# Order of the denominator transfers in a neighbourhood attention, and the place of one weight load

## The diff under test

In the loop over the heads on SyncE's queue, the order was: gather of head h, table of head h+3 (later sequences), spread of head h-1, store of head h, store of a table (first sequence); the spread of the last head followed the loop. It is now: gather, store and spread of head h, table of head h+3, store of a table. On GpSimd's queue, the load of w_v of branch A (1,024 KB in SBUF, cast from float32) followed the multiplication of head 2; it now follows that of head 6.

```diff
@@ pool_att_b @@
         pool_att(pool, s, h)
         if h == 0:
             pool_wqk_a(pool, 1)
-        if h == 2:
+        if h == 6:
             pool.dma_start(out=wv[1][:], in_=wqkv_d.ap()[1][:, 0:4096]).then_inc(s_wv[1], 16)
         if s == 0 and h == 6:
             pool_late(pool, 7)
@@ sp_tables @@
         for h in range(8):
             sp_den_gather(sp, s, h)
+            sp_den_store(sp, s, h)
+            sp_den_spread(sp, s, h)
             if s and h + 3 < 8:
                 sp_table(sp, s, h + 3)
-            if h:
-                sp_den_spread(sp, s, h - 1)
-            sp_den_store(sp, s, h)
             if s == 0 and 1 <= h and h + 2 < 8:
                 sp_table_store(sp, h + 2)
-        sp_den_spread(sp, s, 7)
```

## The computation

```python
qg = q.reshape(B, rows, ncb, NA_COL_BLOCK, H, dh)        # a grid of 32 rows x 64 columns, 8 heads of 64
s = jnp.einsum("bnqhd,binkhd->bhnqik", qr, kr, ...) * scale + bias[None]
s = jnp.where(col_ok[None, None, :, :, None, :], s, NEG_INF)     # window of 8 x 16 around each token
p = jax.nn.softmax(s.reshape(B, H, ncb, NA_COL_BLOCK, kh * NA_COL_SPAN), axis=-1)
return jnp.einsum("bnqik,binkhd->bnqhd", p, vr)
...
ya = _dilated_mixture_attention(qa, ka, va)              # branch A
yb = _neighbourhood_attention(qb, kb, vb, rpb)           # branch B
merged = jax.nn.sigmoid(ga) * (ya @ w_branch_a) + jax.nn.sigmoid(gb) * (yb @ w_branch_b)
out = merged @ w_out                                     # then a ConvFFN
```

## Baseline

| | us |
|---|---|
| median of 3 runs | 3305.89 (3303.05 to 3306.18) |
| profiled execution, its own time | 3298.46 |
| its span on the slowest core (core 1) | 3296.9 |
| spans of the eight cores | 3281.0 to 3296.9 |
| TensorE busy | 3101.4 (94%) |
| VectorE busy | 1806.6 (55%) |
| ScalarE busy | 1447.9 (44%) |
| GpSimd busy | 713.9 (22%) |
| TensorE's share of the chain that ended last | 72% |
| DMA's share of that chain | 13% |

### One profiled run, no edit

The page is one execution under the profiler, slowest core; times in us unless marked ns, Lnnn a source line. Parts: engine busy times, 40 slices in busy tenths (PEclk is TensorE's granted clock), DMA queues, the critical chain, the costliest instruction groups (busy, mean ns, idle before and its releaser), DMA issues.

```text
span 3296.9 us, 52756 instructions; the slowest of 8 cores (3281.0 to 3296.9 us)
## 1 busy us (share of the span) xinstructions
PE 3101.4 (94%) x18692; PEld 1605.0 (49%) x18692; DVE 1806.6 (55%) x2431; ACT 1447.9 (44%) x1946; POOL 713.9 (22%) x454
## 2 busy tenths in 40 slices
PE   2878899989999999999998999999998999899999
PEld 1444584444444445467444444444547644444444
DVE  3422345667776643245567777564233457777732
ACT  3443473344444325467334444332636533444421
POOL 0223220013332011322002333101223101233300
PEclk9989999999999999999999999999999999999999
DMA  7884655442424783346444241576524634342142
GB/s 171 174 163 108 137 106 133 92 116 38 90 39 90 210 216 98 84 111 120 118 93 100 45 84 33 136 215 176 119 75 109 153 71 106 68 77 52 26 128 103
DMA packets 234638, 361.14 MB, mean 110 GB/s; under 512 B 163968, under 2 KB 176784, under 8 KB 227344
## 3 DMA queue, kind: packets, MB, share of 16 engines
q1 hardware_dynamic: 213072, 240.59, 26.7%
q0 software_dynamic: 20736, 116.04, 20.2%
q10 hardware_dynamic: 576, 1.12, 0.1%
HBM read 373.71 MB, written 76.75 MB: 137 GB/s over the span
## 4 chain that ended last, share of the span: by engine, by line
PE 72%; DMA 13%; DVE 5%; ACT 4%; issue 3%; POOL 1%; SPq 0%; DVEq 0%; ACTq 0%; POOLq 0%
PE ps L740 26%; PE ps L584 10%; PE ps L710 10%; PE ps L703 5%; DMA x_next<-x 5%; PE ps L688 4%; PE ps L776 4%; PE ps L611 3%; PE ps L641 3%; PE ps L613 3%; PE ps L572 3%; DMA stat<-sums 1%; DVE ps L1069 1%; DMA w_ada<-w_ada 1%; ACT squares L822 1%
## 5 line engine op out<-in xcount | busy, mean ns | idle before, releaser
L740 PE MATMUL ps<-hT,w_up 128*128 128x512 bf16 x4224 | 918.1, 380 | 12.3 <-DVE t_val L1260 8.1
L740 PEld LDWEIGHTS ps<-hT,w_up 128*128 128x128 bf16 x4224 | 413.2, 98 | 511.7 <-issue 19.0
L867 ACT ACTIVATE exp<-ps 128x1024 bf16<-128x1024 f32 (+7 forms) x432 | 381.7, 890 | 184.3 <-PE ps L613 163.5
L1260 DVE SCALAR_TENSOR_TENSOR t_val<-ps,spt,t_val 128x384 f32<-128x384 f32 (+3 forms) x528 | 359.9, 744 | 175.1 <-ACT t_val L967 168.2
L1313 POOL TENSOR_TENSOR gT<-t_gate,t_val 128x1024 bf16<-128x1024 f32 x132 | 308.5, 2353 | 435.1 <-DVE t_gate L1260 402.0
L776 PE MATMUL ps<-w_down,gT 128*128 128x512 bf16 x1824 | 394.3, 379 | 5.6 <-DMA w_down<-w_down 4.6
L1260 DVE SCALAR_TENSOR_TENSOR t_gate<-ps,spt,t_gate 128x384 f32<-128x384 f32 (+3 forms) x528 | 359.7, 744 | 26.6 <-ACT t_gate L967 19.7
L710 PE MATMUL ps<-hT,w_gate 128*128 128x512 bf16 x1536 | 346.2, 379 | 0.0
L584 PE MATMUL ps<-hT,w_qk 128*128 128x512 bf16 x1536 | 332.5, 379 | 1.8 <-DMA w_qk<-w_qkv 1.8
L776 PEld LDWEIGHTS ps<-w_down,gT 128*128 128x128 bf16 x1824 | 178.2, 98 | 221.7 <-issue 7.4
L967 ACT ACTIVATE t_gate<-ps,spt 128x1024 f32<-128x1024 f32 x132 | 158.8, 1207 | 216.9 <-POOL gT L1313 175.4
(11 more groups left out here) (186 smaller groups left out, 3610.0 us busy)
## 6 DMA issues: line engine op xcount, KB each, us to landing
w_up<-w_up POOLq DMA_DIRECT2D x66, 512.0 KB, 5.9
x_merge<-x SPq DMA_DIRECT2D x48, 512.0 KB, 5.3
x<-x_merge SPq DMA_DIRECT2D x48, 512.0 KB, 2.7
x<-x SPq DMA_DIRECT2D x48, 512.0 KB, 3.7
y<-x SPq DMA_DIRECT2D x48, 512.0 KB, 4.4
x_next<-x SPq DMA_DIRECT2D x32, 512.0 KB, 5.1
rden<-rden_rows SPq DMA_DIRECT2D x24, 512.0 KB, 6.8
w_gate<-w_gate POOLq DMA_DIRECT2D x24, 512.0 KB, 9.9
```

The source lines that it names most:

```text
L740: i = pe.matmul(bank(4 * half + tcn), lhsT=wup[u % 3][:, half * 1024 + k * 128:half * 1024 + k * 128 + 128], rhs=hT[:, k * S + tcn * 512:k ...
L867: act.activation(out=tap(expb[p % NEXP], 1024, 0, [(512, 2), (1, cols)]), in_=bankap(b, 0, [(512, 2), (1, cols)]), func=AF.Exp, scale=0.12 ...
L1260: return dve.scalar_tensor_tensor(out=t[:, lo:hi], in0=bank(b, src, hi - lo), scalar=w, in1=t[:, lo:hi], op0=ALU.mult, op1=ALU.add)
```

## Expected

The prediction took TensorE, busy for 94% of the span, to bound the kernel. Its terms summed as -6 - 4 + 2 = -8 us, giving 3298 us, with a range of 3284 to 3313 us.

## Measured

The kernel now needs 0.60% more time.

The change made the kernel slower: 3322.78 us (median of 5 runs), where the kernel before took 3303.05 us (median of 5) on the same chip. The ratio is 1.0060, with a 95% interval of 1.0047 to 1.0072, so about 20 us.

The account below looks back on a forecast made before the run.

Parts of the forecast that it names:

- w_v moved off the last table saves 6 us: First sequence: w_v, moved to head 6, no longer shares DMA engines with last head's table and small gathers; 6 us saved.
- VectorE no longer waits for GpSimd, 4 us in the later sequences: Later sequences: spread asked for earlier brings GpSimd's multiplication forward, for which VectorE waited; 2 us saved each, 4 in all.
- The later table costs 1 us in each later sequence: SyncE's queue, later sequences: table three heads ahead asked for 5 to 8 us later; charged 1 us each, 2 in all.
- The rival named for the other side: Later sequences: five late tables in each, TensorE stalls some 2 us for most; 3318 us; slower by over 0.2%: chance 0.25.
- No cost of the new order in the first sequence: First sequence: SyncE's wait for the store to land was charged only for the later sequences' tables; no term here.

## Review

### Why the prediction was wrong

The prediction was 3298 us, 8 us faster; the kernel became 20 us slower, and the time lies outside the range of 3284 to 3313 us.

**Main cause.** For each head of the B attention SyncE's queue asks for a gather (8 KB of denominators, which VectorE inverts), a store of the inverted row to DRAM, a spread of that row (512 KB) to the partitions where GpSimd multiplies by it, and, in the second and third sequence, a table of bias and mask (760.5 KB) for three heads later. In the new order the spread follows its own store directly, so the queue sits until the store has landed, and everything behind it comes late. That costs about 29 us, in two parts; the move of w_v (a load of 1,024 KB on GpSimd's queue) gives 9 us back. The new order with w_v where it was took 3336.67 us in one run, 32 us more than the kernel before.

- In the second and third sequence the table of head h+3 comes late. It is asked for behind the gather, the store, the wait for that store to land, and the spread: 7.1 us behind the gather of head 1 instead of 0.6 us. TensorE waited 7.8 and 4.9 us for tables (mean of eight cores), and not at all before. With the new order in these two sequences only, and w_v late, the kernel took 1.0014 of before; with w_v late and the old order everywhere, 0.9972. The difference, 0.42% or 14 us, is this part (12 us if one high run of the six is left out).
- In the first sequence the gathers come late. TensorE waited 21.5 us for VectorE to copy out the four banks that it sums into, against 6.0 us. With the table put back in front of the store, which repairs the later sequences alone, the kernel took 1.0019 of before; less the 0.9972 that is 0.47%, or 15 us.

The parts add up: -0.28% + 0.42% + 0.47% is 0.61%, and 0.60% was measured. So close a fit is partly luck: the intervals are 0.9958 to 0.9985 and 0.9996 to 1.0033, and 1.0019 comes from two runs. The whole change (1.0060) less the new order in the later sequences only (1.0014) gives 0.46% for the first sequence too, though with the table in front the mean clock of the later sequences stayed at 0.975 and 0.984 (0.995 and 0.994 before), so that kernel's 0.47% may hold a little of theirs.

**How a gather comes late.** VectorE's program has the inversion of a head ahead of the copies of the next head. So the copies, and the four banks, wait for the gathered row. In the first sequence of the changed kernel the queue itself held the gather back. SyncE's queue on core 1:

```profile
197.04 0.33 SPq L1596 DMA_DIRECT2D rden_rows<-stat  x1
208.75 0.50 SPq L1605 DMA_DIRECT2D rden<-rden_rows  x1
209.50 0.80 SPq L1587 DMA_DIRECT2D stat<-sums  x1
```

The store of head 0 was asked for at 197.04 us, and the spread, which waits for it to land, at 208.75 us. Only then came the gather of head 1, though VectorE had finished the copies at 199.3 us. Before,

```profile
196.47 0.33 SPq L1598 DMA_DIRECT2D rden_rows<-stat  x1
198.81 0.50 SPq L1589 DMA_DIRECT2D stat<-sums  x1
210.38 0.49 SPq L1607 DMA_DIRECT2D rden<-rden_rows  x1
```

that gather was asked for at 198.81 us, its wait overlapped with the store's, and the row was in VectorE's hands at 211.83 us; now at 214.73 us. TensorE's wait there grew from 5.19 to 8.50 us. The same happened at head 3: the store before it was asked for at 227.47 us, the spread at 237.34 us, the gather at 238.93 us, and TensorE sat 6.85 us. The second way is bytes: a gather is now asked for just behind a spread. The gather of head 4 was asked for 1.4 us behind the spread of head 3, and its row came 10 us later (249.59 to 259.73 us); before, the same gather took 4.4 us (242.65 to 247.08 us). Holding is the larger of the two. Over the gathers of heads 1 to 7, as the mean of the eight cores, the time from VectorE's last copy to the asking rose from 0.9 to 17.9 us. The time from the asking to the inversion was 51.7 us before and 53.8 us after; with w_v late and the old order in this sequence it was 43.5 us, so the order put some 10 us there and w_v's move hid most of it. With the table in front and the spreads of heads 2 to 7 cut to an eighth, 16.4 us of holding stayed (19.4 us with whole spreads), the landing fell from 52.3 to 42.8 us, and TensorE's waits for copies only from 22.3 to 17.4 us.

The Trainium skill, page "DMA: Bandwidth & Descriptors", section "Anatomy of one DMA — SWDGE (gpsimd) path", says that the DMA engines don't wait on semaphores and that any such wait happens on the sequencer that issues. The trace agrees: all of SyncE's queue stood still from 197.4 to 208.75 us. The same page of the Trainium skill, section "Queues, rings and completion order", says that each engine takes the descriptors of a ring in their order. The 10.9 us of the gather of 1308.79 us in the second sequence, behind 1,272 KB of its own queue, agree with it; w_qk, 1,024 KB from GpSimd's queue, was under way too, so this row alone doesn't show how much is order and how much is shared engines.

**The steps, one by one.**

- *w_v moved off the last table saves 6 us.* The mechanism was right and the size a little low. Moved by itself, w_v gave 9 us, with TensorE's wait for cast tables halved, from 12.4 to 6.4 us (mean of cores 0 to 3). TensorE's waits for copies in the later sequences, where the prediction gave this move nothing, fell by 1.9 us.
- *VectorE no longer waits for GpSimd, 4 us in the later sequences.* VectorE's wait for GpSimd did vanish (8.6 us in the second sequence on core 1 before, none in the changed kernel). But TensorE's waits for copies in these sequences were 5.6 us in all before and 2.2 us after, a gain of 3.4 us at most, and less than what the same reordering cost.
- *The later table costs 1 us in each later sequence.* This is the first step that failed, as a term that was mis-sized. It was written that the table would be asked for 5 to 8 us later and that two heads were just enough. The delay was about right: 7.1, 13.0, 6.5 and 7.6 us behind the gathers of heads 1 to 4, where it had been 0.6 us. But "just enough" left no room for w_qk, another load of 1,024 KB, which GpSimd asks for behind its multiplication of head 0; that came earlier, and the two requests, 13 us apart before, now fell together. Where the table of head 4 was asked for behind w_qk, TensorE waited 4.75 to 6.7 us for it; where just ahead, mostly 1.0 us or less. In all, 12.7 us of waits and 14 us of time came of the later tables instead of 2 us. The rival named for the other side, a table that misses the start of its head, was this one. Its waits came at about the price named there; that its total of 3318 us is near the measured time is luck, as it had neither the 9 us that w_v gave nor the 15 us of the first sequence.
- *No cost of the new order in the first sequence.* This is the second step that failed, and it was a missing term of 15 us. The prediction saw that SyncE's queue now waits for the store to land, but charged that only for tables, which this queue doesn't load in the first sequence. The trace of before had the sign: the store of head 0 and the spread that waited for it went out 13.9 us apart, with the next gather asked for in between. The change takes away that overlap.

**Waits of 13 us and a loss of 20 us.** TensorE's waits in the B attention grew by 13 us in the mean of the eight cores. The rest is TensorE's clock, by an estimate; no run isolates it. Windows of the changed kernel around the late table of head 4, core 1 (stretch, length, TensorE, weight load, VectorE, ScalarE, GpSimd, clock, DMA share, GB/s):

```profile
1300.00:1313.00 13.00, 13.00 (x114) 8.97 (x113) 3.00 (x6) 10.20 (x13) 6.08 (x3) 1.00 0.62 157
1313.00:1319.00 6.00, 0.71 (x8) 0.41 (x6) 0.00 (x0) 0.75 (x1) 3.92 (x1) 0.93 0.81 204
1319.00:1325.00 6.00, 5.78 (x27) 3.56 (x28) 2.74 (x5) 2.21 (x3) 0.00 (x0) 0.50 0.40 101
1325.00:1340.00 15.00, 14.87 (x133) 10.34 (x132) 4.17 (x8) 10.94 (x14) 9.44 (x2) 1.00 0.46 138
```

TensorE had been idle for most of 6 us; for the 6 us after that the granted clock was 0.50, that is 1.2 GHz instead of 2.4 GHz, and then 1.00 again. The trace has 27 matmuls in those 6 us, and one of 465 columns took 0.59 us where it took 0.38 us before the wait. Over 1260 to 1390 us the mean clock of the eight cores fell from 0.995 to 0.963, and over 2310 to 2450 us from 0.994 to 0.974. As an estimate, 130 us times 0.032 plus 140 us times 0.020 is 7 us, which with the 13 us of waits makes the 20 us. The first sequence agrees. There, with the old order and w_v late, TensorE waited 14.5 us in all at a mean clock of 0.949 (180 to 330 us); in the changed kernel it waited 23.9 us at 0.918. That is 9.4 us of waits and, as an estimate, 150 us times 0.031 or 5 us of clock, where 15 us were measured.

### What to carry to other kernels

A queue that waits for one transfer to land before it asks for the next turns two latencies that overlapped into a sum. Before chaining transfers in a shared in-order queue, look in the trace for what used to be asked for between the two, and how long the first one takes at its worst, not in its median. In such a queue, small transfers that an engine waits for belong ahead of large ones, and what has slack should be judged by the busiest stretch it may share. A transfer asked for earlier can bring a later one with it: here the earlier multiplication moved a 1,024 KB load towards the late table. A load moved away from a stretch of small transfers can be worth its own test: here one half of the change was a gain, hidden under the other half.

### What the runs showed of the hardware

- The same 8 KB store to DRAM landed within 1.5 us in a quiet stretch (1305.48 to 1306.97 us) and within 11.7 us (197.04 to 208.75 us) in the first sequence, where the casts of tables and weights were under way.
- A wait of 5.5 us cost TensorE more than itself: the granted clock was at its lower level for about 6 us afterwards. A table that is late now and then is dearer than its waits say.
